# Three layer entries of a two-block transformer on one core: x, h and the first products made in pairs of tiles instead of fours

**Trace summary.** One profiled execution on the slowest core, in us unless ns is written; L12 is line 12 of the kernel. 1 busy time (PEld: TensorE's weight loads), 2 busy tenths in 40 slices (PEclk: granted clock), 3 DMA queues, 4 the chain that ended last, 5 costly groups with the idle time before them and its releaser, 6 DMA issues.

```text
span 2575.7 us, 53569 instructions
## 1 busy us (share of the span) xinstructions
PE 2540.2 (99%) x21372; PEld 2437.2 (95%) x21372; DVE 1695.7 (66%) x2352; ACT 1212.0 (47%) x1647; POOL 61.2 (2%) x119
## 2 busy tenths in 40 slices
PE   6999999999999999999999999999999999999999
PEld 3778889999999999999999999999999999999999
DVE  3489957776666666558655755554766666776667
ACT  2334455644444444446554544444544444444445
POOL 0010000000000000000100000000000000000000
PEclk9999999999999999999999999999999999999999
DMA  9998868466666666565555455555455655555554
GB/s 401 392 369 313 301 237 307 142 223 227 228 225 225 225 223 195 187 189 157 184 162 155 155 187 182 185 183 183 152 179 186 195 188 187 187 187 187 187 183 140
DMA packets 136608, 547.36 MB, mean 213 GB/s; under 512 B 15312, under 2 KB 15568, under 8 KB 124080
## 3 DMA queue, kind: packets, MB, share of 16 engines
q1 hardware_dynamic: 126288, 474.08, 55.9%
q0 software_dynamic: 9760, 68.94, 7.3%
q10 hardware_dynamic: 448, 2.75, 0.3%
HBM read 543.59 MB, written 2.12 MB: 212 GB/s over the span
## 4 chain that ended last, share of the span: by engine, by line
PE 91%; DVE 3%; DMA 3%; ACT 2%; issue 1%; DVEq 0%; ACTq 0%; SPq 0%
PE bank L1862 19%; PE bank L1863 19%; PE bank L1864 19%; PE bank L2065 9%; PE bank L2067 9%; PE bank L2066 9%; DMA ada_pre<-in_ada_first 2%; PE bank L1898 1%; DVE w_lo L1121 1%; ACT w_hi L556 1%; PE bank L1932 1%; PE bank L1956 1%; PE bank L1957 1%; PE bank L1958 1%; DMA raw<-in_w_in 1%
## 5 line engine op out<-in xcount | busy, mean ns | idle before, releaser
L1121 DVE TENSOR_TENSOR w_lo<-raw,w_hi 128x1024 fp32r<-128x1024 f32 x836 | 1015.0, 1224 | 666.4 <-ACT w_hi L556 665.6
L556 ACT ACTIVATE w_hi<-raw 128x1024 fp32r<-128x1024 f32 x836 | 875.1, 1057 | 864.9 <-PE bank L1864 446.3
L1862 PE MATMUL bank<-h_hi,w_hi 128*128 128x258 f32 (+1 forms) x2576 | 730.9, 284 | 1.2 <-DVE tg L1470 0.8
L1863 PE MATMUL bank<-h_lo,w_hi 128*128 128x258 f32 (+1 forms) x2576 | 727.0, 282 | 0.0
L1864 PE MATMUL bank<-h_hi,w_lo 128*128 128x258 f32 (+1 forms) x2576 | 726.9, 282 | 0.0
L1862 PEld LDWEIGHTS bank<-h_hi,w_hi 128*128 128x128 f32 x2576 | 484.9, 188 | 4.2 <-issue 3.2
L1863 PEld LDWEIGHTS bank<-h_lo,w_hi 128*128 128x128 f32 x2576 | 485.0, 188 | 0.8 <-issue 0.7
L1864 PEld LDWEIGHTS bank<-h_hi,w_lo 128*128 128x128 f32 x2576 | 484.9, 188 | 0.0
L2065 PE MATMUL bank<-hid_hi,w_hi 128*128 128x256 f32 x1280 | 353.5, 276 | 0.0
L1862 PE MATMUL bank<-h_whole_hi,w_hi 128*128 128x256 f32 x1280 | 353.5, 276 | 0.0
L2066 PE MATMUL bank<-hid_lo,w_hi 128*128 128x256 f32 x1280 | 353.3, 276 | 0.0
(11 more groups left out here) (271 smaller groups left out, 3422.3 us busy)
## 6 DMA issues: line engine op xcount, KB each, us to landing
raw<-in_w_in SPq DMA_DIRECT2D x208, 512.0 KB, 4.3
raw<-in_w_ffn_up SPq DMA_DIRECT2D x176, 512.0 KB, 4.3
ada_raw<-in_ada_w POOLq DMA_DIRECT2D x64, 1024.0 KB, 7.6
raw<-in_w_gate SPq DMA_DIRECT2D x88, 512.0 KB, 4.2
raw<-in_w_up SPq DMA_DIRECT2D x88, 512.0 KB, 4.2
raw<-in_w_down SPq DMA_DIRECT2D x88, 512.0 KB, 4.2
raw<-in_w_ffn_down SPq DMA_DIRECT2D x88, 512.0 KB, 4.4
ada_pre<-in_ada_first SPq DMA_DIRECT2D x32, 1024.0 KB, 10.2
```

Source lines behind the costliest of these rows:

```text
L556: act.activation(w_hi[:, slot], raw[:, slot], ACT.Copy).then_inc(hi_ready, 1)
L1121: dve.tensor_tensor(w_lo[:, slot], raw[:, slot], fp(w_hi[:, slot]), ALU.subtract).then_inc(lo_ready, 1)
L1862: pe.matmul(dst, wh, x_hi(kt), start=first and k == 0, stop=False)
L1863: pe.matmul(dst, wh, x_lo(kt), start=False, stop=False)
```

**Timings so far.**

- time, median of 3 runs: 2575.47 us (2575.42 to 2575.74)
- the profiled execution: its own time, span: 2577.5 us, 2575.7 us
- PE (TensorE matmul) busy: 2540.2 us, 99%
- DVE (VectorE) busy: 1695.7 us, 66%
- ACT (ScalarE) busy: 1212.0 us, 47%
- chain that ended last: PE 91%, DVE 3%, DMA 3%, ACT 2%
- first unread product of the first and last entry: about 464 and 1811 us from the start

**Task.**

```python
def rms_norm(x, g):
    x32 = x.astype(jnp.float32)
    y = x32 * lax.rsqrt(jnp.mean(x32 * x32, axis=-1, keepdims=True) + RMS_EPS)
    return (y * g.astype(jnp.float32)).astype(x.dtype)
...
    x = x + g1[:, None, :] * rms_norm(y, mix_post_g[l])        # entry 0: this x ...
    h = rms_norm(x, ffn_pre_g[l]) * (1.0 + sc2[:, None, :]) + sh2[:, None, :]
    y = swiglu_ffn(h, w_gate[l], w_up[l], w_down[l])           # ... feeds w_gate
    x = x + g2[:, None, :] * rms_norm(y, ffn_post_g[l])        # entry 1
...
    h = rmsnorm(r, mix_pre_g[l])                               # second block, 272 rows
    mix = mixer_block(h, w_in[l], b_in[l], w_attn_o[l], pool_w[l], pool_scale[l], w_pool_o[l], w_out[l])
    r = r + rmsnorm(mix, mix_post_g[l])                        # entry 2
    h = rmsnorm(r, ffn_pre_g[l])
    ff = conv_ffn(h, w_up[l], conv_w[l], conv_b[l], w_down[l])
```

**Change tried.** VectorE's order within a quarter (pairs p0, p1) was: normed p0, normed p1, added p0, added p1, conversions, low p0, low p1. It becomes: normed p0, added p0, normed p1, low p0, added p1, conversions, low p1. TensorE waits for h by pairs of tiles and takes each pair for both groups before the next pair, so both halves of a quarter are in use at once, and the first is released after three quarters of the two halves' work where it was released after half of it. The sum of squares and the sum's total stand before the last two quarter-steps of the last quarter. The unread products are two per entry in place of four. ScalarE's order and the numbers of conversions are the same.

```diff
--- before.py
+++ after.py
@@ -1209,22 +1209,26 @@
                                                  scalar=gain[:, kt:kt + 1], in1=fp(h_hi[step][:, kt, h_cols]), op0=ALU.mult, op1=ALU.subtract)\
                            .then_inc(h_ready, 1)
 
+                def added(p):
+                    dve.wait_ge(y_normed, 8 * step + p + 1)
+                    dve.tensor_tensor(xt[:, 2 * p:2 * p + 2, cols], xt[:, 2 * p:2 * p + 2, cols],
+                                      src[:, 2 * p:2 * p + 2, cols], ALU.add).then_inc(x_ready, 1)
+
                 for q in range(4):
-                    pairs = (2 * q, 2 * q + 1)
+                    p0, p1 = 2 * q, 2 * q + 1
                     if gain is not None and q == 3:
                         convert()
-                    for p in pairs:
-                        normed(p)
-                    for p in pairs:
-                        dve.wait_ge(y_normed, 8 * step + p + 1)
-                        dve.tensor_tensor(xt[:, 2 * p:2 * p + 2, cols], xt[:, 2 * p:2 * p + 2, cols],
-                                          src[:, 2 * p:2 * p + 2, cols], ALU.add).then_inc(x_ready, 1)
+                    normed(p0)
+                    added(p0)
+                    normed(p1)
+                    if gain is not None:
+                        low(p0)
+                    added(p1)
                     if gain is not None:
                         if q:
                             for _ in range(EARLY[q - 1] - (q == 3)):
                                 convert()
-                        for p in pairs:
-                            low(p)
+                        low(p1)
                 if gain is not None:
                     for _ in range(EARLY[3]):
                         convert()
@@ -2181,25 +2185,48 @@
 
                 width = sq_cols.stop - sq_cols.start
                 a = banks.pair
-                keep_busy(4)
+                keep_busy(2)
                 for q in range(4):
-                    for g in range(2):
-                        if q == 3 and g == 0:
-                            pe.wait_ge(xsq_ready, 8 * step + 8)
-                            for kt in range(KT):
-                                r = 32 * (kt % 4)
-                                mm = pe.matmul(bank[r:r + 32, B_N, 0:width], ones[:, 0:32], squared[:, kt, sq_cols],
-                                               start=kt < 4, stop=kt >= KT - 4)
-                            mm.then_inc(quads_summed, 1)
-                        if q == 3 and g == 1:
-                            pe.wait_ge(quads_copied, step + 1)
-                            pe.matmul(bank[:, B_N, 0:width], spread[:, :], stat[:, 0:width], start=True, stop=True)\
-                              .then_inc(quads_total, 1)
-                        if g == 0:
-                            pe.wait_ge(h_ready, KT * (step + (2 if step else 1)) + 4 * q + 4)
-                        cols = next_cols if g and next_cols else first_cols
-                        half(lambda kt: h_hi[step][:, kt, cols], lambda kt: h_lo[step][:, kt, cols], range(4 * q, 4 * q + 4),
-                             cols.stop - cols.start, q == 0, q == 3, pair=a ^ g)
+                    for p in range(2):
+                        for g in range(2):
+                            if q == 3 and p == 1 and g == 0:
+                                pe.wait_ge(xsq_ready, 8 * step + 8)
+                                for kt in range(KT):
+                                    r = 32 * (kt % 4)
+                                    mm = pe.matmul(bank[r:r + 32, B_N, 0:width], ones[:, 0:32], squared[:, kt, sq_cols],
+                                                   start=kt < 4, stop=kt >= KT - 4)
+                                mm.then_inc(quads_summed, 1)
+                            if q == 3 and p == 1 and g == 1:
+                                pe.wait_ge(quads_copied, step + 1)
+                                pe.matmul(bank[:, B_N, 0:width], spread[:, :], stat[:, 0:width], start=True, stop=True)\
+                                  .then_inc(quads_total, 1)
+                            pe.wait_ge(h_ready, KT * (step + (2 if step else 1)) + 4 * q + 2 * p + 2)
+                            cols = next_cols if g and next_cols else first_cols
+                            two_tiles(q, p, g, a ^ g, h_hi[step][:, :, cols], h_lo[step][:, :, cols], cols.stop - cols.start)
+                    for _ in range(2):
+                        halves.next()
+                for _ in range(2):
+                    banks.close()
+
+            def two_tiles(q, p, g, pair, x_hi, x_lo, width):
+
+                slot = (halves.mod(RING) + g) % RING
+                if p == 0:
+                    pe.wait_ge(lo_ready, halves.at(1, RING + 1 + g))
+                if q == 0 and p == 0:
+                    for o in range(2):
+                        pe.wait_ge(bank_free[2 * pair + o], banks.had[pair].at(1, 1))
+                for k in (2 * p, 2 * p + 1):
+                    kt = 4 * q + k
+                    for o in range(2):
+                        wh = w_hi[:, slot, k, o * 128:o * 128 + 128]
+                        wl = w_lo[:, slot, k, o * 128:o * 128 + 128]
+                        dst = bank[:, 2 * pair + o, 0:width]
+                        pe.matmul(dst, wh, x_hi[:, kt], start=kt == 0, stop=False)
+                        pe.matmul(dst, wh, x_lo[:, kt], start=False, stop=False)
+                        mm = pe.matmul(dst, wl, x_hi[:, kt], start=False, stop=kt == KT - 1)
+                if p == 1:
+                    mm.then_inc(half_used, 1)
 
             pe.wait_ge(spread_ready, 5)
             pair_sums(0, (pair_squared, 8))
```

**Effect.** The kernel needs nearly the same time, 0.44% more.

| kernel | median | range of its runs | ratio to before, 95% interval |
|---|---|---|---|
| before | 2575.74 us | 2575.42 to 2578.02 | |
| changed | 2588.06 us | 2586.78 to 2589.07 | 1.0044 [1.0032, 1.0055] |

The change makes the kernel 12.3 us slower. The profiled executions have spans of 2575.7 and 2586.3 us, 10.6 us apart; the smaller difference is one of samples, since the profiled execution of the kernel before took 2577.5 us, 1.8 us above its median, and that of the changed kernel is its median. TensorE's work is the same but for the unread products (2540.2 us busy before, 2538.9 us after), so the difference is idle time, and a little clock.

A forecast was written before the change was run, and what follows sets the result against it. TensorE was taken to bound the kernel, at the entries too. -1.3 + 4.1 + 1.4 us, less some overlap and rounding, gave +3.7 us for first and last entry, middle +2.8: together +10.2, 2585.5 us, range 2578.5 to 2593.

The forecast's parts named there:

- The earlier start: At each entry, TensorE's first product with h was to come about 1.3 us earlier, at 467.2 us in the first.
- the stalls in the sum: In the first entry, TensorE's waits for the odd halves, wanted earlier, and for conversions that slip: 4.1 us.
- The late conversions: In the first entry, x of each second pair waits behind h_lo: sixth half at about 482.5 us, eighth at 490.2 us.
- some overlap and rounding: In the first entry's sum, an unspecified amount taken off -1.3 + 4.1 + 1.4 us to give +3.7 us.
- The idle time at the end: After the total of squares, TensorE has 1.4 us of products left in place of 2.9 us: 1.4 us more idle.
- Per entry: The sum for each entry: +3.7 us for the first, the last alike, and +2.8 us for the middle one.
- The clock: In the new stalls, falls of the granted clock could cost a few us more.
- The way to faster: Conversions keep pace, so all three entries keep the start's gain less the end's idle time: 2573 us; chance of faster 0.06.

**Why the prediction was right.**

**The outcome.** Slower was forecast, 2585.5 us, +10.2 us. The changed kernel took 2588.06 us, 12.3 us more than before.

**The main cause.** In the changed kernel TensorE waits at the entries for the low parts of weight halves, which VectorE has not converted in time: 9.3 us in nine waits, where the kernel before has none. It takes both halves of a quarter at once, so it wants every second half 1.4 us earlier; and VectorE and ScalarE deliver conversions later (the sixth half by 1.8 us, the eighth by 2.6 us in the first entry), since x of each second pair stands behind the first pair's h. Moving one conversion from the last quarter to the second (`EARLY` 1, 2, 2, 2) in the otherwise unchanged new kernel took it to 2580.58 us, 7.5 us less. Each against the kernel before in its own series of runs, that is +3.9 us in place of +12.3 us. That shows the placing of conversions to be the main cause. It needs both halves of the change for its full size: VectorE's order alone cost 4.3 us (2581.01 against 2576.68 us), TensorE's order alone 3.9 us (2580.62 us), and the two together 12.3 us. VectorE's delay alone fits into the slack that TensorE's old order leaves, with no wait for a low part; TensorE's order alone uses most of that slack up, with two waits of 0.7 us for a low part.

**The earlier start** was put at 1.3 us per entry. It was 1.54 us in the first entry (2.99 against 4.53 us from VectorE's first operation), 1.33 and 1.62 us in the others. But it was entered in the sum as a gain, and the whole change with four unread products shows how little it is worth: TensorE started 2.5 us later in the last entry, the total of squares stood at the same place (30.67 against 30.69 us), and the kernel took 2588.48 us. Subtracting it was right only because the stalls in the sum were reckoned from the early start and so contained it.

**The late conversions.** The sixth of an entry's eight weight halves was forecast for about 482.5 us and the eighth for 490.2 us. In the trace they are ready at 481.73 and 489.31 us, with the entry itself starting 0.45 us earlier; so they were forecast 0.3 to 0.4 us late. The stalls were put at 4.1 us in the first entry. By the starts of the steps, TensorE runs from 466.80 us to the squares' products at 491.06 us, 24.26 us, for 14 steps (12 products each) of 1.43 us, 20.0 us: 4.2 us of stalls. The kernel before has 0.5 us of such gaps too, mostly at its first product (468.79 to 486.42 us for 12 steps, 17.1 us), so the change added 3.7 us. The wait table shows only 3.0 us; it goes by the modelled ends of pipelined products, and leaves out the small gaps at the start of a step. The terms of the forecast, -1.3, +4.1 and +1.4 us, make +4.2 us, from which 0.5 us was taken off as "some overlap and rounding" without a working. Measured, -1.5, +3.7 and +1.4 us make +3.6 us with nothing taken off. So the stalls were put 0.4 us too high and the discount made up for it. That these two met is luck, but a small one.

**The idle time at the end** was put at 1.4 us in the first and last entry. The wait for the bank went from 0.4 to 1.8 us in each, and from the total of squares to the next group it is 3.83 us in both kernels. It is a fixed chain, and taking products away from beside it turns into idle time. Each kernel with TensorE's new order has the 1.8 us, the one with VectorE's new order alone has 0.4 us.

**Per entry.** +3.7 us was forecast for the first and last entry and +2.8 us for the middle one. From VectorE's first operation to the next group the first entry went from 30.82 to 34.48 us, +3.66 us, and the last from 30.89 to 34.54 us, +3.65 us. The middle one's total came 3.95 us later, and 12 products fewer follow it (1.5 us), so +2.5 us.

**What was left out of the sum.** The clock was named only as a few us more that could come on top. In the profiled execution a stretch at the lower clock fell behind the last entry, where the kernel before has none. The table by windows of the changed kernel has, as start:end us, width, TensorE's busy us, granted clock, DMA share and GB/s:

```profile
1849.00:1859.00 10.00, 8.18 (x56) 0.83 0.24 66
```

10 us at 0.83 is 1.7 us. With it, and with the 0.45 us by which the first entry began earlier, the entries give 3.66 + 2.5 + 3.65 + 1.7 - 0.45 = 11.1 us, against 10.6 us between the two spans; 0.3 us of the rest are shorter waits for a tile `sm` between the middle and the last entry (4.8 us before, 4.5 us after). The medians are 12.3 us apart and the spans only 10.6 us, because the profiled execution of the kernel before took 2577.5 us, 1.8 us above its median.

**The way to faster** was put at 2573 us: the start's gain kept in three entries, less the idle time at the end. By its own terms that is 3 x 1.3 less 2 x 1.4 us, 1.1 us of gain and 2574.4 us. It supposed that conversions keep pace; this did not come about even when they were placed better: with `EARLY` (1, 2, 2, 2) the kernel took 2580.58 us, still 3.9 us above before. In its profiled execution, the fastest of ten, the entries add about 1.1, 0 and 1.1 us: the 1.4 us more of idle time before the next group and about 1.2 us of stalls that are left outweigh the earlier start. What makes up the rest of the 3.9 us is open.

**A miss behind the prediction.** TensorE's new order alone was expected to cost 0.7 us and cost 3.9 us. So it is not true that this order is nearly free by itself. Its total in the first entry came 1.06 us late where 0.7 us was expected, the middle entry gained 0.2 us where 0.7 us was expected, and its trace has two stretches of lower clock on real products, one of 1.7 us after the first entry and one that made the last entry's total 0.9 us later than the first's. That trace is of the slowest of its ten executions, 1.5 us above the median, so the clock's share in the 3.9 us is not settled.

**What to carry to other kernels.**

When a consumer is reordered to use two buffers at once, write down when each buffer is first wanted and when it is released, and compare it with where its producer makes it; a start that comes earlier makes every such date earlier too. To tell whether a start is worth anything, delay it: if the end stays where it was, something in between sets the pace. Products that run beside a fixed chain (root, reciprocal, reading a bank) cost nothing there, and moving them ahead of that chain makes the engine idle by as much (here 1.4 us).

**What the runs showed of the hardware that was not expected.**

The lower clock does not fall in a fixed place. Before the last entry's first h, four unread products (in eight records, starting at 1811.39 us) had a mean granted clock of 0.68 from 1811 to 1815 us in the kernel before. In the changed kernel two of them ran at 1.00 (four records in 1.92 us), and a fall came behind the entry instead (0.83 from 1849 to 1859 us); the same idle time of 1.8 us behind the first entry was not followed by one (1.00 from 495 to 509 us). With TensorE's order alone the fall hit real products in the last entry, 0.215 us apart in place of 0.119 us, about 1.2 against 2.4 GHz. "TensorE: Matmul & The Clock Gate" of the Trainium skill, in Part 1, names these two states, and says that where the transition comes varies between runs of one kernel; the traces agree with the two states, and show the varying place only between kernels. So unread products can take a stretch of lower clock upon themselves. Whether two are fewer than that needs was not settled: the changed kernel with four took as long as with two (2588.48 against 2588.06 us), and in its trace the lower clock also fell behind the first and the last entry, on real products.

An operation of VectorE that waits for the one directly before it starts a little later than an independent one. After the change, `normed` starts at 463.81 us, `added` on its result at 464.53 us, 0.72 us later, and the independent `normed` that follows at 465.14 us, 0.61 us later. In the kernel before, where two `normed` of this shape follow each other, the second starts 0.60 us after the first (two of 0.68 us in 1.28 us). "VectorE: DVE Perf Modes" of the Trainium skill, in "The DRAIN you can't avoid", says that a semaphore after each of eight copies in a chain costs nothing extra. Here, where an operation also waits for the result of the one before it, its start came 0.11 us later than that of an independent one, and for such a pair the measurement decides; it occurs four times in an entry of the changed kernel. VectorE, first entry after:

```profile
463.81 0.69 DVE L1202 TENSOR_TENSOR y<-y,bank 128x512 f32<-128x512 f32 x1 [0.80 <-PE bank L2156]
464.53 0.69 DVE L1214 TENSOR_TENSOR xt<-xt,y 128x512 f32<-128x512 f32 x1
465.14 0.68 DVE L1202 TENSOR_TENSOR y<-y,bank 128x512 f32<-128x512 f32 x1
```
